# Attention and the cell of a two-block kernel in stages half a unit apart, with the cell's units in the order values, keys, queries

## The chip, the cores and the metric

The kernel runs on one core of one Trainium2 chip. What counts is the time of one execution on the device, in microseconds (us). The core has TensorE (matmuls), VectorE, ScalarE and GpSimd, each with its own list of instructions that it works off in order, and SyncE, which issues the transfers of weights. In the profile they are called PE, DVE, ACT, POOL and SP.

## What is computed

Two transformer blocks follow each other on 512 tokens of width 1024, in fp32. The change touches the mixer of the second block alone, which runs an mLSTM cell and a sliding-window attention on the same input:

```python
def token_mixer(h, w_in, ml_conv_w, ml_conv_b, ml_i_b, ml_f_b, ml_norm_g, attn_sinks, attn_norm_g, w_out):
    proj = h @ w_in
    qk_ml, v_ml, o_ml, gates, q_at, kv_at = jnp.split(proj, cuts, axis=-1)
    qk_ml = jax.nn.silu(causal_dwconv(qk_ml, ml_conv_w, ml_conv_b))
    q_ml, k_ml = ...                     # 4 heads of 128; k scaled by 128 ** -0.5
    i_pre = gates[..., :ML_H] + ml_i_b
    logf = jax.nn.log_sigmoid(gates[..., ML_H:] + ml_f_b)
    h_ml = rms_norm(mlstm_chunkwise(q_ml, k_ml, v_ml, i_pre, logf), ml_norm_g)
    h_ml = h_ml * jax.nn.sigmoid(o_ml)
    q_at, k_at, v_at = rope(q_at), rope(k_at), ...   # 8 heads of 64, 2 key/value groups
    o_at = rms_norm(sliding_window_attention(q_at, k_at, v_at, attn_sinks), attn_norm_g)
    return jnp.concatenate([h_ml, o_at], axis=-1) @ w_out
```

## The kernel before

**Units.** Each weight matrix is cut into units of up to 2048 columns per partition (1 MB), listed by `plan_units`. A unit goes through four steps. SyncE loads it to `raw`; ScalarE copies it, rounded, to `w_hi` (`split_hi`); GpSimd writes the rest to `w_lo` in four pieces (`split_lo`); TensorE multiplies (`project`). The activations too are held as `h_hi` and `h_lo`, so each product is three matmuls (hi·hi, lo·hi, hi·lo). A full unit is 48 matmuls of 512 columns, and `project(u, 0)` and `project(u, 1)` issue 24 each: a half. `raw`, `w_hi` and `w_lo` have two buffers each, so that the split of unit u+1 waits for the end of unit u−1. Results land in four PSUM banks `main0` to `main3`, which `evict` empties.

**Steps.** Whatever else has to be done (rotations, attention, cell) is a step with a name, placed by `plan_steps` ahead of a unit (`before`), after its first half (`mid`) or after its second (`end`). Every engine runs through the same units and steps in the same order and does its own part of each. TensorE: before, half 0, mid, half 1, end. ScalarE: before, the split of the next unit, eviction of the first half's banks, mid, eviction of the second half's, end. VectorE: before, eviction, mid, eviction, end. `by_rank` sorts the steps of one place by name, and those without a rank stay behind in the order in which they were added. The small matmuls of the steps use four more PSUM banks, A to D (`BANKS_OF`); each use waits until the last has been read (`aux_free`).

**The units of the second mixer.** `KV` and `QA0`, `QA1` (keys, values and queries of the attention), `GA` (gates of the cell), four `QK` (queries of the cell in tags 0 and 1, keys in tags 2 and 3), `V0`, `V1` (its values), `O0`, `O1` (its output gate), then `WO`, the output projection. A `QK` bank is evicted by a convolution: ScalarE takes the first tap (`Identity`), VectorE adds three, ScalarE does `Tanh`, and VectorE finishes the silu with a later eviction or step (`finish_silu`). The gates unit has two groups of 4 columns, each padded to 128, thus two jobs.

**Attention** has 8 blocks q (4 chunks of 128 tokens, 2 groups of heads). Step `att_scores`: TensorE writes scores to banks B and C; VectorE scales, masks and takes the maximum in `prob`; ScalarE takes four exponentials and one more for the sinks. Step `att_turn`: TensorE transposes the probabilities into B and C, ScalarE copies them to `prob_t`. Step `att_out`: TensorE multiplies with the values into D, VectorE divides by the sum. After every second block ScalarE squares, GpSimd takes the root and VectorE scales the chunk, in the same step. `prob`, `prob_t` and the small sums in `att` have one buffer. One block takes one unit.

**The cell.** `ml_gates` takes Abs, Exp and Ln of the forget gate on ScalarE, scans on VectorE, and four exponentials again on ScalarE. `ml_columns` transposes the result for all chunks. `k_turn` scales the key of a head on ScalarE, transposes it on TensorE and copies it on ScalarE. Then for each chunk c `ml_scores` and `ml_out`, and `join`, which transposes both halves of the result to feed `WO`.

## Time and profile before

| | us |
|---|---|
| median of 3 runs | 1898.7 (1897.71 to 1898.96) |
| profiled execution | 1899.32 |
| its span in the trace | 1897.5 |
| TensorE busy | 1704.9 (90%) |
| VectorE busy | 874.3 (46%) |
| ScalarE busy | 637.6 (34%) |
| GpSimd busy | 799.2 (42%) |

The span is what the trace covers; the time of an execution is some 1.8 us longer. In the timeline, a row gives the start of an instruction or of a group, its length, and in brackets how long the engine was idle ahead of it and which instruction released it. Matmuls overlap: one of 512 columns has a length of 0.39 us and the next starts 0.227 us later. The granted clock is that of TensorE, as a share of 2.4 GHz.

### The profile page before, as it was taken

What the parts mean: (1) busy time and instruction counts of PE and PEld (TensorE: products, weight loads), DVE (VectorE), ACT (ScalarE), POOL (GpSimd) and SP (SyncE); (2) the same over time, 40 slices, a digit from 0 to 9 for tenths busy, and PEclk for the clock granted to TensorE, in tenths of its full rate; (3) what the DMA queues carried; (4) which work ended last, traced back from release to release, by engine and by line L of the source; (5) the groups of instructions that cost most, each with busy time, mean ns of one, the idle gap of its engine ahead of it and who ended that gap; (6) DMA issues with size and microseconds to landing.
All of it is one profiled execution on the core that took longest, in us unless ns stands there. A gap on an engine that the chain in (4) does not pass through costs nothing.

```text
span 1897.5 us, 20659 instructions
## 1 busy us (share of the span) xinstructions
PE 1704.9 (90%) x7616; PEld 1368.1 (72%) x7616; DVE 874.3 (46%) x1153; ACT 637.6 (34%) x827; POOL 799.2 (42%) x639
## 2 busy tenths in 40 slices
PE   3988999999979997999999987788869699999995
PEld 1666788787857885788888856667757377888884
DVE  5536455544484344543343455552561655203424
ACT  3534434343223223431143222443222434324331
POOL 1263555455444553455445523232134145444441
PEclk7988999999989998999999988897879799999998
DMA  8111112122324541345534531111002033232221
GB/s 308 45 67 45 67 67 89 67 89 89 122 82 166 185 177 68 131 142 185 186 136 153 178 133 48 64 50 62 23 23 71 22 130 126 76 120 89 84 92 58
DMA packets 35234, 195.22 MB, mean 103 GB/s; under 512 B 3904, under 2 KB 4032, under 8 KB 19648
## 3 DMA queue, kind: packets, MB, share of 16 engines
q1 hardware_dynamic: 23616, 151.96, 22.3%
q10 hardware_dynamic: 11520, 41.95, 6.4%
q8 instruction: 62, 1.02, 0.2%
q14 instruction: 36, 0.29, 0.0%
HBM read 191.80 MB, written 2.10 MB: 102 GB/s over the span
## 4 chain that ended last, share of the span: by engine, by line
PE 70%; DVE 14%; ACT 6%; POOL 5%; issue 3%; DMA 1%; DVEq 0%; SPq 0%; ACTq 0%; POOLq 0%
PE main L717 54%; PE main L713 8%; POOL w_lo L561 4%; ACT w_hi L1018 2%; DVE rstd L1591 1%; PE auxB L741 1%; DVE tmp L1391 1%; DVE h_lo L1621 1%; DVE tmp L1531 1%; PE auxD L820 1%; DMA ada_first<-w_ada 1%; DVE x L1606 1%; DVE ysum L1605 1%; DVE tmp L1730 1%; PE auxD L733 1%
## 5 line engine op out<-in xcount | busy, mean ns | idle before, releaser
L561 POOL TENSOR_TENSOR w_lo<-raw,w_hi 128x512 fp32r<-128x512 f32 (+1 forms) x525 | 707.6, 1379 | 903.8 <-ACT w_hi L1018 903.6
L717 PE MATMUL main<-h_hi,w_hi 128*128 128x512 f32 (+1 forms) x1144 | 460.4, 402 | 44.5 <-POOL w_lo L561 16.9
L717 PE MATMUL main<-h_lo,w_hi 128*128 128x512 f32 (+1 forms) x1144 | 451.9, 395 | 0.0
L717 PE MATMUL main<-h_hi,w_lo 128*128 128x512 f32 (+1 forms) x1144 | 451.7, 395 | 0.0
L1018 ACT ACTIVATE w_hi<-raw 128x2048 fp32r<-128x2048 f32 (+3 forms) x136 | 249.3, 1833 | 261.2 <-PE main L717 222.4
L717 PEld LDWEIGHTS main<-h_hi,w_hi 128*128 128x128 f32 (+1 forms) x1144 | 218.0, 191 | 110.1 <-issue 27.7
L717 PEld LDWEIGHTS main<-h_hi,w_lo 128*128 128x128 f32 (+1 forms) x1144 | 217.5, 190 | 48.3 <-issue 1.0
L717 PEld LDWEIGHTS main<-h_lo,w_hi 128*128 128x128 f32 (+1 forms) x1144 | 218.5, 191 | 42.9
L1531 DVE SCALAR_TENSOR_TENSOR tmp<-main,par,tmp 128x511 f32<-128x511 f32 x88 | 65.9, 749 | 176.3 <-ACT tmp L1107 174.7
L1556 DVE SCALAR_TENSOR_TENSOR ada_acc<-ada_raw,cs,ada_acc 128x1024 f32<-128x1024 f32 x70 | 115.3, 1648 | 29.2 <-DMA ada_raw<-w_ada 21.3
L713 PE MATMUL main<-w_hi,h_hi 128*128 128x512 f32 (+1 forms) x256 | 105.6, 412 | 19.8 <-POOL w_lo L561 10.2
L713 PE MATMUL main<-w_hi,h_lo 128*128 128x512 f32 (+1 forms) x256 | 101.8, 397 | 0.0
L713 PE MATMUL main<-w_lo,h_hi 128*128 128x512 f32 (+1 forms) x256 | 101.5, 397 | 0.0
L717 PE MATMUL main<-f_hi,w_hi 128*128 128x512 f32 x256 | 100.0, 391 | 0.0
L717 PE MATMUL main<-f_hi,w_lo 128*128 128x512 f32 x256 | 99.7, 389 | 0.0
L717 PE MATMUL main<-f_lo,w_hi 128*128 128x512 f32 x256 | 99.6, 389 | 0.0
L1391 DVE SCALAR_TENSOR_TENSOR tmp<-main,half,tmp 128x511 f32<-128x511 f32 (+2 forms) x96 | 71.9, 748 | 48.0 <-ACT tmp L1028 45.5
L713 PEld LDWEIGHTS main<-w_hi,h_hi 128*128 128x128 f32 x256 | 52.0, 203 | 33.9 <-POOL w_lo L561 11.0
L717 PE MATMUL main<-g_hi,w_hi 128*128 128x512 f32 x176 | 68.7, 390 | 0.8 <-POOL w_lo L561 0.8
L717 PE MATMUL main<-g_lo,w_hi 128*128 128x512 f32 x176 | 68.5, 389 | 0.0
L717 PE MATMUL main<-g_hi,w_lo 128*128 128x512 f32 x176 | 68.5, 389 | 0.0
L1485 DVE TENSOR_TENSOR tmp<-tmp 128x512 f32<-128x512 f32 x32 | 24.7, 771 | 93.5 <-ACT f_hi L1079 93.5
(329 smaller groups left out, 2390.8 us busy)
## 6 DMA issues: line engine op xcount, KB each, us to landing
raw<-stream SPq DMA_DIRECT2D x119, 1024.0 KB, 4.9
ada_raw<-w_ada ACTq DMA_DIRECT2D x80, 512.0 KB, 4.2
ada_first<-w_ada SPq DMA_DIRECT2D x16, 512.0 KB, 6.8
raw<-stream SPq DMA_DIRECT2D x8, 768.0 KB, 4.1
raw<-stream SPq DMA_DIRECT2D x8, 640.0 KB, 3.8
x<-x_in SPq DMA_DIRECT2D x2, 2048.0 KB, 10.6
out<-x SPq DMA_DIRECT2D x8, 256.0 KB, 2.0
con<-consts SPq DMA_DIRECT2D x1, 486.0 KB, 3.7
```

The costliest lines, as they stand in the source:

```text
L561: ins = nc.gpsimd.tensor_tensor(w_lo[:, s, a:b], raw[:, s, a:b], w_hi[:, s, a:b], ALU.subtract)
L713: ins = nc.tensor.matmul(bank[:, 0:u.cols], a[:, ka_, chunk(t)], w[:, k, :], start=start, stop=stop)
L717: ins = nc.tensor.matmul(bank[0:n, :], w[:, k, col:col + n], a[:, ka_, :], start=start, stop=stop)
L733: ins = nc.tensor.matmul(aux["D"][:, :], ones, tmp[:, k % 2, :], start=(k == 0), stop=(k == KD - 1))
L741: ins = nc.tensor.matmul(bank[:, t:t + 1], acc[:, chunk(t)], ones[:, 0:1], start=True, stop=True)
L820: ins = nc.tensor.matmul(bank[:, HD * k:HD * (k + 1)], decay[:, k, :], xdt[:, 0, HD * k:HD * (k + 1)], start=True, stop=True)
L1018: run_act(w_hi[:, s, 0:k], raw[:, s, 0:k], ACT.Copy).then_inc(hi_done, 1)
L1391: ins = stt(acc[:, d:SEQ], bank[:, 0:SEQ - d], w[:, 3 - d:4 - d], acc[:, d:SEQ], ALU.mult, ALU.add)
L1485: link(tt(tmp[:, 2 + n % 2, :], tmp[:, n % 2, :], tmp[:, n % 2, :], ALU.mult))
L1531: link(stt(acc[:, d:SEQ], bank[:, 0:SEQ - d], wt, acc[:, d:SEQ], ALU.mult, ALU.add))
L1556: link(stt(acc, src, c, acc, ALU.mult, ALU.add))
L1591: link(nc.vector.reciprocal(rstd[:, :], rstd[:, :]))
```

## The change

- **Order of the units.** After `GA` come `V0`, `V1`, then the four `QK` units with the keys (tags 2, 3) ahead of the queries (0, 1), then `O0`, `O1`.
- **Gates in one job.** The second group of gates starts at column 32 of the first job, so that the unit has 36 columns and 24 matmuls. Both groups are evicted with two copies and two additions.
- **Attention** moves on by one block per half unit: `att_scores` q in the half `first + q`, `att_turn` two halves later, `att_out` three halves later, counted from `V0`'s first half. There are two buffers for the probabilities and for the turned ones (the second ones lie in `og`, which is written only later) and four for the sums. The norm becomes two steps, `att_square` and `att_norm`.
- **Gates' steps** are divided: `ml_gates` after `GA`, `ml_scan` in `V0`, `ml_exp` after `V0`, `ml_columns` in the middle of `V1`. `k_turn` moves to the halves of the second key unit and of the first query unit. `ml_scores` of chunk c stands in the half c counted from `O0`, `ml_out` one half later, the last ahead of `WO`.
- **Ranks.** Within one place the order is now rope_q, ml_columns, att_turn, att_out, att_scores, k_turn, ml_out, ml_scores, then the steps without a rank.
- `join` multiplies `hm` with the output gate one chunk at a time in place of all four first.

```diff
-    u += [Unit("GA", "w_in_2", 0, KD, [(GATES2, MH, P - MH), (GATES2 + MH, MH, P - MH)], "h")]
-    u += [Unit("QK", "w_in_2", 0, KD, [(256 * i, 256, 0)], "h", tag=i) for i in range(4)]
+    u += [Unit("GA", "w_in_2", 0, KD, [(GATES2, MH, 32 - MH), (GATES2 + MH, MH, 0)], "h")]
     u += [Unit(f"V{i}", "w_in_2", 4 * i, 4, [(2 * MW, MW, 0)], "h", ak0=4 * i, token_major=True,
                first=(i == 0), last=(i == 1)) for i in range(2)]
+    u += [Unit("QK", "w_in_2", 0, KD, [(256 * i, 256, 0)], "h", tag=i) for i in (2, 3, 0, 1)]
...
-    mid[at["GA"][0]] += [("rope_q", 0), ("rope_q", 1)]
-    end[at["GA"][0]] += [("rope_q", 2), ("rope_q", 3), ("ml_gates", 0)]
-    mid[at["QK"][1]] += [("ml_columns", 0)]
+    end[at["GA"][0]] += [("rope_q", 0), ("rope_q", 1), ("ml_gates", 0)]
+    mid[at["V0"][0]] += [("rope_q", 2), ("rope_q", 3), ("ml_scan", 0)]
+    end[at["V0"][0]] += [("ml_exp", 0)]
+    mid[at["V1"][0]] += [("ml_columns", 0)]
     for hd in range(MH):
-        (end, mid)[hd % 2][at["QK"][3] + (hd + 1) // 2].append(("k_turn", hd))
-    n = at["GA"][0]
+        slot(2 * at["QK"][1] + hd).append(("k_turn", hd))
+    end[at["QK"][3]] += [("silu_last", 0)]
+    first = 2 * at["V0"][0]
     for q in range(2 * TC):
-        end[n + q + 1].append(("att_out", q))
-    for q in range(2 * TC):
-        mid[n + q + 1].append(("att_turn", q))
-        end[n + q].append(("att_scores", q))
-    end[at["V1"][0]] += [("ml_scores", 0)]
-    mid[at["O0"][0]] += [("ml_out", 0), ("ml_scores", 1)]
-    end[at["O0"][0]] += [("ml_out", 1), ("ml_scores", 2)]
-    mid[at["O1"][0]] += [("ml_out", 2), ("ml_scores", 3)]
-    before[at["WO"][0]] += [("ml_out", 3)] + [("join", c) for c in range(TC)]
+        slot(first + q).append(("att_scores", q))
+        slot(first + q + 2).append(("att_turn", q))
+        slot(first + q + 3).append(("att_out", q))
+    for i in range(TC):
+        slot(first + 2 * i + 5).append(("att_square", i))
+        slot(first + 2 * i + 6).append(("att_norm", i))
+    for c in range(TC):
+        slot(2 * at["O0"][0] + c).append(("ml_scores", c))
+        (slot(2 * at["O0"][0] + c + 1) if c + 1 < TC else before[at["WO"][0]]).append(("ml_out", c))
+    before[at["WO"][0]] += [("join", c) for c in range(TC)]
...
-    rank = ["silu", "b_turn", "ssd_out", "ssd_scores", "xs_turn", "ssd_turn"]
+    rank = ["silu", "b_turn", "ssd_out", "ssd_scores", "xs_turn", "ssd_turn", "rope_q", "ml_columns", "att_turn", "att_out",
+            "att_scores", "k_turn", "ml_out", "ml_scores"]
...
+        probs = [prob[:, :, :], og[:, 0:2, :].rearrange("p a (j k) -> p (a j) k", k=2 * P)]
+        probs_t = [prob_t[:, :, :, :], og[:, 2:4, :].rearrange("p a (j r k) -> p (a j) r k", r=2, k=P)]
...
             def att_turn(q, n):
                 rs_ = 1 if q < 2 else 0
-                if q:
-                    read_by_pe(("att_out", q - 1), 0)
+                if q >= 2:
+                    read_by_pe(("att_out", q - 2), 0)
...
             def k_turn(hd, n):
-                act.wait_ge(conv_s, 24 + 4 + hd + 1)
+                act.wait_ge(conv_s, 24 + hd + 1)
                 link(run_act(qk[:, 4 + hd, :], qk[:, 4 + hd, :], ACT.Copy, scale=float(MD) ** -0.5))
                 act.sem_inc(kt_ready, 1)
...
             def att_scores(q, n):
                 g = q % 2
                 ks = slice(P, 2 * P) if q < 2 else slice(0, 2 * P)
-                kn = ks.stop - ks.start
+                pr, st = probs[q % 2], att[:, q % 4, :]
+                if q >= 2:
+                    full(("att_turn", q - 2), 1)
...
                 if c == 0:
                     finish_heads()
-                    for k in range(TC):
-                        stt(hm[:, k, :], og[:, k, :], 1.0, hm[:, k, :], ALU.add, ALU.mult).then_inc(ml_out, 1)
+                stt(hm[:, c, :], og[:, c, :], 1.0, hm[:, c, :], ALU.add, ALU.mult).then_inc(ml_out, 1)
```

How the lists of the engines stand now, at three places. In the names, `con` holds the identity for transposes, `auxA` to `auxD` are the banks A to D, and `kt_ready` counts scaled keys.

TensorE, behind the half in which the first key is transposed. Before, in the end of the last `QK` unit: key (auxA<-con,qk), output of a block (auxD), scores of the next one (auxB, auxC), next half.

```order
L906 MATMUL auxA<-con,qk 128x128 [waits kt_ready,conv_s,aux_freeA]
L906 MATMUL auxA<-con,qk 128x128 x3
L885 MATMUL auxD<-va,prob_t 128x64 [waits kv_ready,pt_ready,aux_freeD]
L885 MATMUL auxD<-va,prob_t 128x64 x7
L859 MATMUL auxB<-ka,qa 128x256 [waits aux_freeB,ka_ready,qa_ready]
L859 MATMUL auxB<-ka,qa 128x256
L859 MATMUL auxC<-ka,qa 128x256 [waits aux_freeC]
L859 MATMUL auxC<-ka,qa 128x256
L713 MATMUL main3<-w_hi,h_hi 128x512 [waits norm_lo,main_free3,norm_hi,lo_done]
```

Now, behind the first half of the second key unit: turn of block 4 (auxB, auxC), output of block 3 (auxD), scores of block 6 (auxB, auxC), then the key.

```order
L876 MATMUL auxB<-con,prob 128x128 [waits aux_freeB,sm_exp]
L876 MATMUL auxB<-con,prob 128x128 x3
L876 MATMUL auxC<-con,prob 128x128 [waits aux_freeC]
L876 MATMUL auxC<-con,prob 128x128 x3
L889 MATMUL auxD<-va,og 128x64 [waits kv_ready,pt_ready,aux_freeD]
L889 MATMUL auxD<-va,og 128x64 x7
L863 MATMUL auxB<-ka,qa 128x256 [waits aux_freeB,ka_ready,qa_ready]
L863 MATMUL auxB<-ka,qa 128x256
L863 MATMUL auxC<-ka,qa 128x256 [waits aux_freeC]
L863 MATMUL auxC<-ka,qa 128x256
L910 MATMUL auxA<-con,qk 128x128 [waits kt_ready,conv_s,aux_freeA]
L910 MATMUL auxA<-con,qk 128x128 x3
```

The turn and the scores of another block share banks B and C within one place, and the key stands behind the scores.

ScalarE, at the same place. Before: eviction of a `QK` bank (Identity, Tanh), scale and copy of the key, then the Square and the exponentials.

```order
L1028 ACTIVATE tmp<-main2,half 128x512 [waits act_chain,main_full2,conv_s]
L1030 ACTIVATE tmp<-tmp 128x512 [waits conv_d]
L1299 ACTIVATE qk<-qk 128x512 [waits conv_s]
L1303 ACTIVATE k_tok<-auxA 128x4x128 [waits act_chain,aux_fullA,col_ready]
L1283 ACTIVATE quant,att<-qa 128x512 [waits act_chain,at_rs,aux_fullA,at_raw]
L1262 ACTIVATE prob,att<-prob,att 128x256 [waits sm_max]
L1262 ACTIVATE prob,att<-prob,att 128x256 x3
L1263 ACTIVATE att<-att 128x4
L1018 ACTIVATE w_hi<-raw 128x2048 [waits main_full2,raw_in1]
```

Now: Square, split of the weights, eviction of a `QK` bank, the copies of block 4's turned probabilities, the exponentials of block 6, and then the scale and the copy of the key.

```order
L1287 ACTIVATE quant,att<-qa 128x512 [waits aux_fullA,at_raw]
L1023 ACTIVATE w_hi<-raw 128x2048 [waits main_full3,raw_in0]
L1033 ACTIVATE tmp<-main0,half 128x512 [waits main_full0,conv_s]
L1035 ACTIVATE tmp<-tmp 128x512 [waits conv_d]
L1279 ACTIVATE prob_t<-auxB 128x512 [waits aux_fullB,aux_fullD]
L1279 ACTIVATE prob_t<-auxC 128x512 [waits act_chain,aux_fullC]
L1270 ACTIVATE prob,att<-prob,att 128x256 [waits act_chain,sm_max]
L1270 ACTIVATE prob,att<-prob,att 128x256 x3
L1271 ACTIVATE att<-att 128x4
L1305 ACTIVATE qk<-qk 128x512 [waits conv_s]
L1309 ACTIVATE k_tok<-auxA 128x4x128 [waits act_chain,aux_fullA,col_ready]
```

The copies of the turn come behind the eviction and the scale of the key behind the exponentials.

ScalarE at the gates, before: four copies of rotated queries (qa<-auxA), the gates' Abs, Exp, Ln with their table loads, the gates' exponentials.

```order
L1018 ACTIVATE w_hi<-raw 128x2048 [waits main_full0,raw_in0]
L1254 ACTIVATE qa<-auxA 128x512 [waits aux_fullA]
L1254 ACTIVATE qa<-auxA 128x512 [waits act_chain,aux_fullA] x3
L1288 ACTIVATE v1<-k_tok 4x512 [waits act_chain,mg_x]
L1289 ACT_TABLE_LOAD
L1289 ACTIVATE v1<-v1 4x512 [waits act_chain]
L1290 ACT_TABLE_LOAD
L1290 ACTIVATE v1<-v1,con 4x512 [waits act_chain]
L1292 ACT_TABLE_LOAD
L1292 ACTIVATE quant<-v1 4x512 [waits mg_x]
```

Now two copies stand ahead of the gates and two behind them and behind a split of weights.

```order
L1023 ACTIVATE w_hi<-raw 128x2048 [waits main_full0,raw_in0]
L1261 ACTIVATE qa<-auxA 128x512 [waits aux_fullA]
L1261 ACTIVATE qa<-auxA 128x512 [waits act_chain,aux_fullA]
L1292 ACTIVATE v1<-k_tok 4x512 [waits act_chain,mg_x]
L1293 ACT_TABLE_LOAD
L1293 ACTIVATE v1<-v1 4x512 [waits act_chain]
L1294 ACT_TABLE_LOAD
L1294 ACTIVATE v1<-v1,con 4x512 [waits act_chain]
L1023 ACTIVATE w_hi<-raw 128x2048 [waits main_full1,raw_in1]
L1261 ACTIVATE qa<-auxA 128x512 [waits aux_fullA]
L1261 ACTIVATE qa<-auxA 128x512 [waits act_chain,aux_fullA]
```

The last two copies have moved behind the three functions of the gates and behind the split for `V1`.

## Rows read from the trace of the kernel before

**Rows 1.** Page, part 1: busy us of each engine, share of span, instructions
```profile
PE 1704.9 (90%) x7616; PEld 1368.1 (72%) x7616; DVE 874.3 (46%) x1153; ACT 637.6 (34%) x827; POOL 799.2 (42%) x639
```

**Rows 2.** Table by stretch: length, busy us by engine, clock, DMA share, GB/s
```profile
1187.47:1403.53 216.06, 180.04 (x870) 147.87 (x869) 104.78 (x221) 76.93 (x155) 52.72 (x50) 0.89 0.13 46
```

**Rows 3.** Chain that ended last: start us, length, engine, result, line, count
```profile
1187.64 5.44 PE main L717 x24
...
1219.01 7.09 PE main L717 x24
...
1255.67 5.92 PE main L717 x24
...
1306.27 1.73 PE auxD L885 x16
...
1424.95 0.77 PE main L717
```

**Rows 4.** Timeline of TensorE: start, length us, instruction, count [idle before <-releaser]
```profile
1217.89 0.69 PE L872 MATMUL auxB<-con,prob 128*128 128x128 f32 x2 [8.91 <-ACT att L1263]
...
1253.70 1.11 PE L872 MATMUL auxB<-con,prob 128*128 128x128 f32 x4 [3.71 <-ACT att L1263]
...
1271.76 0.66 PE L872 MATMUL auxB<-con,prob 128*128 128x128 f32 x4 [0.87 <-ACT att L1263]
...
1334.34 1.52 PE L913 MATMUL auxB<-qk 128*128 128x128 f32 x8 [1.91 <-DVEq L1749]
```

**Rows 5.** Timeline of TensorE: a turn's first bank, a block's scores, full clock
```profile
1299.31 0.60 PE L872 MATMUL auxB<-con,prob 128*128 128x128 f32 x4
...
1307.93 1.13 PE L859 MATMUL auxB<-ka,qa 64*128 64x256 f32 x4
...
1308.90 1.02 PE L859 MATMUL auxC<-ka,qa 64*128 64x256 f32 x4
```

**Rows 6.** Timeline of ScalarE, eviction of a projection, bank copy, scale of a key
```profile
1261.67 0.78 ACT L1028 ACTIVATE tmp<-main,half 128x512 f32<-128x512 f32 x1 [1.22 <-PE main L717]
...
1264.89 0.63 ACT L1030 ACTIVATE tmp<-tmp 128x512 f32<-128x512 f32 x1 [2.44 <-DVEq L1395]
...
1300.41 0.60 ACT L1271 ACTIVATE prob_t<-auxB 128x512 f32<-128x512 f32 x1 [0.24 <-ACT k_tok L1303]
...
1301.98 0.63 ACT L1299 ACTIVATE qk<-qk 128x512 f32<-128x512 f32 x1 [0.18 <-ACT prob_t L1271]
```

**Rows 7.** Timeline, one block's softmax: mask, first exponential, split of weights
```profile
1309.10 0.69 DVE L1746 SCALAR_TENSOR_TENSOR prob<-auxB,con 128x512 f32<-128x512 f32 x1 [0.56 <-PE auxB L859]
...
1312.52 0.51 ACT L1262 ACTIVATE prob<-prob,att 128x256 f32<-128x256 f32 x1 [5.55 <-DVE att L1753]
...
1314.60 1.90 ACT L1018 ACTIVATE w_hi<-raw 128x2048 fp32r<-128x2048 f32 x1
```

**Rows 8.** Timeline of VectorE and ScalarE: rotations of queries, gates' steps
```profile
1189.02 0.28 DVE L1515 TENSOR_TENSOR hm<-tmp 128x128 f32<-128x128 f32 x1
...
1191.09 1.38 DVE L1515 TENSOR_TENSOR hm<-tmp 128x128 f32<-128x128 f32 x1
...
1203.10 0.63 ACT L1288 ACTIVATE v<-k_tok 4x512 f32<-4x512 f32 x1 [0.25 <-DVEq L1777]
...
1207.74 0.68 DVE L1780 SCALAR_TENSOR_TENSOR k_tok<-k_tok,v 4x512 f32<-4x512 f32 x1 [4.73 <-ACT v L1290]
...
1213.89 0.63 ACT L1292 ACTIVATE quant<-v 4x512 f32<-4x512 f32 x1 [4.89 <-DVE v L1789]
...
1216.10 0.40 ACT L1262 ACTIVATE prob<-prob,att 128x128 f32<-128x128 f32 x1
```

**Rows 9.** Timeline: last matmuls of two cell chunks, VectorE's last step between
```profile
1350.38 0.71 PE L943 MATMUL auxC<-tmp,k_tok 128*128 128x129 f32 x4 [0.51 <-DVEq L1834]
...
1360.11 0.70 DVE L1824 TENSOR_TENSOR tmp<-v,qcol 128x516 f32<-128x516 f32 x1 [0.25 <-DVE tmp L1819]
...
1402.74 0.79 PE L943 MATMUL auxC<-tmp,k_tok 128*128 128x129 f32 x4 [0.51 <-DVEq L1834]
```

More of the change, by code:

```diff
@@ L623, in join @@
                                             ALU.subtract).then_inc(jn_lo, 1)
-            stages = {"seg_rows": seg_rows_, "ssd_scores": ssd_scores, "ssd_out": ssd_out, "att_out": att_out,
+            stages = {"seg_rows": seg_rows_, "ssd_scores": ssd_scores, "ssd_out": ssd_out, "att_square": att_square,
                       "ml_out": ml_out_, "join": join}
@@ L872, in att_turn @@
                             ins = nc.tensor.transpose(bank[:, 2 * P * j + P * r:2 * P * j + P * (r + 1)],
[L873 removed]
+                                                      probs[q % 2][:, 2 * b + j, chunk(r)], ident)
                     ins.then_inc(full, 1)
@@ L884, in att_out_ @@
                             continue
-                        ins = nc.tensor.matmul(bank[:, AD * j:AD * (j + 1)], prob_t[:, j, r, :],
+                        ins = nc.tensor.matmul(bank[:, AD * j:AD * (j + 1)], probs_t[q % 2][:, j, r, :],
                                                va[:, i - 1 + r, AD * g:AD * (g + 1)], start=(r == 0 or i == 0), stop=(r == 1))
@@ L1274, in att_turn, with att_square @@
                     act.sem_inc(pt_ready, 1)
[L1276 to L1284 removed]
+            def att_square(i, n):
+                act.wait_ge(at_raw, 2 * i + 2)
+                read_by_pe(("ml_columns", 0), 0)
+                run_act(quant[:, :], qa[:, i, :, :].rearrange("p t d -> p (t d)"), ACT.Square,
+                        accum_out=att[:, i % 4, 25:26]).then_inc(at_sq, 1)
             def ml_gates(i, n):
@@ L1290, in ml_gates, with ml_exp @@
                 run_act(row_e, row_e, ACT.Ln, bias=ones[0:MH, 0:1]).then_inc(mg_e, 1)
+            def ml_exp(i, n):
                 act.wait_ge(mg_x, 2)
@@ L1320, in _ @@
                       "b_turn": b_turn, "ssd_scores": ssd_scores, "ssd_norm": ssd_norm, "ssd_out": ssd_out, "ssd_turn": ssd_turn, "window": window,
-                      "rope_k": rope_k, "rope_q": rope_q, "att_scores": att_scores, "att_turn": att_turn, "att_out": att_out,
-                      "ml_gates": ml_gates, "k_turn": k_turn, "ml_scores": ml_scores, "join": join}
+                      "rope_k": rope_k, "rope_q": rope_q, "att_scores": att_scores, "att_turn": att_turn, "att_square": att_square,
+                      "ml_gates": ml_gates, "ml_exp": ml_exp, "k_turn": k_turn, "ml_scores": ml_scores, "join": join}
             count = {}
```

78 lines of the change are left out of this document (38 added, 40 removed).

## The prediction

> **What bounds the kernel now.** The page gives TensorE 90% of the span, so I looked for the stretch where it is not fed [rows 1]. The part that the change rewrites runs from the first gate matmul, at 1187.5, to the first matmul of WO, at 1424.95 [rows 3]: 237.5 us. Up to the end of the cell, at 1403.5, the mean granted clock is 0.89 [rows 2]. In it stand 18 stretches of 24 projection matmuls. At the full clock one takes 5.44 us [rows 3], 5.45 on the mean of 24 starts; call it a half (half of a weight unit). Eighteen are 98 us. Between them come small fp32 matmuls (scores, transposes, outputs, cell), some 59 us at the full clock, and 21.4 us from the last cell matmul (1403.5, [rows 9]) to WO. The rest is idle time and time lost to the clock. Idle pieces before an instruction of TensorE were 8.91, 3.71, 0.87, 1.91 us among others [rows 4]; all of them up to 1403.5, summed over the timeline of this stretch, are 36 us. In each the releaser is ScalarE or VectorE: a softmax or a scaled key not yet there. After the longer ones the granted clock was at its lower level (1.2 GHz) for a while: the half from 1219.0 took 7.09 us, that from 1255.7 5.92 [rows 3], and the two transposes at 1253.7 have 1.11 a bank where those at 1271.8 have 0.66 [rows 4]. Up to 1403.5 a mean of 0.89 is 22% of 216 us at the lower level, 47 us; some 12 of those were idle, so 35 us of work ran at half speed and lost about 18.
>
> So what counts is: fewer matmuls, less waiting, fewer falls of the clock.
>
> **The gates.** One job of 24 matmuls in place of two: −5.45 us, all on TensorE's path. Its weights are 288 columns in place of 2048, so in the half before VectorE's rotations no longer run beside GpSimd's split of them, and the last rotation ends before the next split begins at about 1189.7; in the old order it took 1.38 us a piece beside that split against 0.28 a moment earlier [rows 8]. That brings the gates' first step on VectorE from 1195.2 to about 1193.1, the end of their matmuls, and the memsets' end to 1197.4. The Trainium skill (GPSIMD Engine Reference, 1. Specifications) says that GpSimd's SBUF interfaces are shared with VectorE and contend with instructions that have two SBUF inputs; by it the rotations speed up as I take it, without it this paragraph's shift would be 2.1 us smaller, and the silu steps, which also have two SBUF inputs, may take longer beside a split.
>
> **New wait 1, the first V half (H0).** ScalarE now runs the gates' Abs, Exp, Ln with two table loads (1203.10 to 1207.74, when VectorE goes on with the result: 4.6 us [rows 8]) and then the split of V1's weights (1.90 us, [rows 7]) ahead of the copy of rope_q 2. TensorE has one bank for those transposes, so rope_q 3 waits: H0 ends at 1200.4, ScalarE is there at 1197.5 + 4.6 + 1.9 = 1204.0, copy 0.6; the transposes start at 1204.7. About 3.7 us idle. H0 with scores 0 takes 11.3, H1 with scores 1 6.5: 1212.9.
>
> **New wait 2, V1's first half (H2).** The scans run on VectorE (6.1 us, 1207.74 to 1213.89, where ScalarE takes over [rows 8]) only after block 0's mask, then block 1's, then ScalarE's exponentials, then ml_exp (1213.89 to 1216.10, 2.2 us [rows 8]): mg_s at about 1221.0, where TensorE asks at 1218.3. 2.7 idle. Behind it ScalarE must first empty two V banks, which wait for ml_columns, before it copies the turned block 0; scores 2 wait for that bank, 2.4 us more. H2 takes 14.6, H3 9.1: 1236.6.
>
> **New wait 3, each key or query half with a block (H4 to H9).** This is the point on which the sum rests. In one half now stand: turn of block q−2 (banks B, C), output of q−3 (D), scores of q (B, C again). From the end E of the half's matmuls, ScalarE does Identity (0.78), waits for VectorE's three convolution steps, does Tanh (ends 3.85 after its start, [rows 6]: 1261.67 to 1265.52), and only then copies bank B (0.60). So B is free at E+4.65. TensorE has done its transposes (0.8, [rows 5]) and the output (1.73 [rows 3]) at E+2.45: 2.2 us idle in each half. Before, the scores stood a half later than the turn and nothing waited. Then 1.9 us of scores (1307.93, 1308.90 [rows 5]): next half at E+6.6, 12.2 us per half. The split of weights (1.90) that stands ahead of the eviction on ScalarE adds 1.0 in H4, and 2.0 in H6, where the Square of att_square is ahead of it too.
>
> **New wait 4, the key transposes.** They come after the scores of the same half in each engine's list. On ScalarE the scale of the key (0.63 [rows 6]) comes behind the exponentials of the block just scored. From TensorE's first score matmul (1307.93) to VectorE's mask (1309.10), the first exponential (1312.52) and the split that follows the last one (1314.60) [rows 5, 7] are 6.7 us; the scale ends at +7.4, the transposes can start at +7.7. TensorE is there at +1.9: 5.8 us idle, in H6 and in H7. In H8 and H9 no scores stand, only the turn copies and the scale: idle 3.6 us each, and again 12.2 per half.
>
> Sum at the full clock: H4 13.15, H5 12.2, H6 20.5, H7 18.5, H8 and H9 12.2 each, from 1236.6 to 1325.4. H10 has output 7 only (7.2), H11 nothing (5.45): 1338.0.
>
> **The cell.** H12 with scores 0 takes 7.75: 1345.8. Then one chunk per half. VectorE sets the pace: from the end of a chunk's last matmul (1351.1) to the end of its work for the next (1360.11 + 0.70) are 9.7 us [rows 9], then 3.1 of matmuls: 12.8 a chunk, and TensorE needs 12.6, so the two are level. Attention no longer stands between them: before, three chunks took 52.4 (1351.1 to 1403.5). First chunk done at 1355.3; three more, 38.4, to 1393.7. The last one has no half beside it: where 1.8 us were idle before it, now about 6. The gating of hm by chunk, in place of four first, brings GpSimd's first h_lo forward by 1.7, but VectorE's three steps a chunk are then as long as GpSimd's two: I take 0.3 off 21.4. WO at 1414.8. At the full clock all along the stretch takes 227.3 us against 237.5, −10.1.
>
> **The clock.** No row shows it for the new order. Falls are to be expected where TensorE waits: H2, H4, H6 (twice), H7 (once, perhaps twice), H8, H9, in part H5, two of four cell chunks, some 10 places. One fall cost from 0.5 us (1255.7) to 1.65 us (1219.0) in the half alone [rows 3], and with the small matmuls about 2.6 on the mean of before's seven (18/7). Bounds: 5 to 26 us. I take 1.8 a place, near the 1.65, since part of the slowed matmuls lie ahead of a wait that they only shorten: 18.5. −10.1 + 18.5 = +8.4 us. On the profiled execution's 1899.3 that is 1907.7; the median lies 0.6 lower: 1907.
>
> In other words: waits rise from 36 to some 54 us (+18), the job of the gates gives 5.45, and the clock costs what it did.
>
> **Rivals.** *The clock holds* better, because the idle pieces are shorter and even (no 8.9 any more) and the cell loses attention's gaps: a loss of 5 us in place of 18.5, so −10.1 + 5: 1894, and down to 1889 at no loss. Faster. It decides from a loss below 6.3 us on. For it: 0.87 us idle left the transposes behind it at 0.66 a bank. Against it: behind 1.91 us eight matmuls of 128 columns took 1.52 us, where four take 0.60 [rows 4, 5]. The Trainium skill (TensorE: Matmul & The Clock Gate, HAM oscillation — how this bites in real kernels) says that idle gaps between bursts bring the gate back down on each round; by it the loss is nearer my upper bound. *In between*, a loss of 6.3 to 14 us: 1895 to 1902.5, not told from no change. *The waits on ScalarE are not there* as I read them, because the copies find room: then waits 3 and 4 (2.2 x 4, 2 x 5.8, 2 x 3.6, 3.0) go, 30 us, and the kernel ends at 1860 to 1885, which is what attention in half-unit stages would give if it did what it says. Against it stand the lists, in which the copy follows the Tanh and the scale follows the exponentials. *Worse*: each fall costs 2.6 or more: 1915 and above.
>
> **How the numbers follow.** Forecast 1902.5 to 1916 with chance 0.53; clock holds 0.17; in between 0.18; waits not there 0.08; worse 0.04. About 0.2% (3.8 us) is what a measurement of this kernel tells from no change. Faster 0.25, same 0.18, slower 0.57. The range leaves out the waits' rival and the worst case, and reaches into that of the clock: 1889 to 1917.
>
> **What would show it.** In the new profile: idle before the second pair of rope_q transposes near 4 us, released by ScalarE; before the scores in the key halves near 2 us, released by ScalarE's prob_t copy; before the key transposes near 5.8, 5.8, 3.6, 3.6, released by the scale; cell chunks of about 13 us; the stretch from the first gate matmul to WO 246 us, with a mean clock of 0.83 to 0.88. A stretch under 230 us would refute it: then either the clock was up or the copies were not late.

## The result, and the profile after

| | before | changed |
|---|---|---|
| median (range) | 1898.96 us (1897.71 to 1901.73) | 1907.25 us (1905.93 to 1910.54) |
| ratio, 95% interval | | 1.0046 [1.0035, 1.0057] |
| span of the profiled execution | 1897.5 us | 1908.7 us |
| first gate matmul to first matmul of WO | 237.5 us | 247.2 us |

The change made the kernel 0.46% slower, 8.3 us by the medians; 1907.0 had been forecast. A second measurement of the changed kernel gave 1907.33 us, 1.0037 [1.0023, 1.0051].

The page of the changed kernel (engines, then the granted clock in 40 slices); [rows 1] has the row of TensorE before:

```profile
PE 1701.4 (89%) x7592; PEld 1364.2 (71%) x7592; DVE 873.7 (46%) x1155; ACT 635.7 (33%) x827; POOL 793.4 (42%) x636
...
PEclk7988999999989998999999988887979799999998
```

Busy time from the first gate matmul to WO, the changed kernel and then the kernel before. Columns: window, length, busy us of PE, PEld, DVE, ACT, POOL, granted clock, DMA share, GB/s.

```profile
1189.96:1437.21 247.25, 184.36 (x877) 149.08 (x876) 117.44 (x240) 83.18 (x164) 65.09 (x60) 0.83 0.11 39
```
```profile
1187.47:1424.95 237.48, 188.20 (x902) 153.41 (x900) 117.71 (x244) 83.79 (x164) 64.05 (x61) 0.86 0.12 42
```

TensorE runs fewer matmuls (877 against 902), is busy for 3.8 us less, and takes 9.8 us more: where it worked before it now waits. The sums of TensorE's waits over this stretch say for whom. Before (line waited at, releaser, us in total, times, longest):

```profile
PE auxB L872 <- ACT att L1263: 13.5, 3, 8.9
PE auxA L906 <- ACTq L1300: 9.0, 3, 5.0
PE auxA L955 <- DVE hm L1874: 7.2, 1, 7.2
```

And after:

```profile
PE auxA L910 <- ACTq L1306: 18.3, 4, 5.5
PE auxB L863 <- ACTq L1281: 13.3, 5, 3.7
PE auxA L960 <- DVE hm L1887: 11.4, 4, 7.3
PE auxA L847 <- ACTq L1262: 4.0, 2, 3.3
PE auxC L922 <- DVEq L1860: 3.9, 3, 2.0
```

The waits for the softmax (L1263, 13.5 us) are gone. In their place stand 13.3 us before scores (L863, for ScalarE's copy of the bank), and those before the keys' transposes (L910, for ScalarE's scaling) have doubled from 9.0 to 18.3 us. 4.0 us stand before rotated queries, and the join waits 11.4 us for `hm` in place of 7.2. The single waits, from TensorE's timeline of the changed kernel (start, us, then the idle time before it and its releaser); [rows 4] has those of before:

```profile
1206.88 0.66 PE L847 MATMUL auxA<-con,hm 128*128 128x128 f32 x4 [3.30 <-ACTq L1262]
...
1223.85 0.66 PE L897 MATMUL auxA<-con,quant 128*128 128x128 f32 x4 [1.25 <-ACT quant L1301]
...
1228.75 2.04 PE L863 MATMUL auxB<-ka,qa 64*128 64x256 f32 x4 [2.01 <-ACTq L1281]
...
1254.03 2.04 PE L863 MATMUL auxB<-ka,qa 64*128 64x256 f32 x4 [3.74 <-ACTq L1281]
...
1270.38 1.10 PE L863 MATMUL auxB<-ka,qa 64*128 64x256 f32 x4 [2.02 <-ACTq L1281]
...
1284.00 2.04 PE L863 MATMUL auxB<-ka,qa 64*128 64x256 f32 x4 [3.39 <-ACTq L1281]
...
1293.22 1.09 PE L910 MATMUL auxA<-con,qk 128*128 128x128 f32 x4 [5.47 <-ACTq L1306]
...
1341.67 1.09 PE L910 MATMUL auxA<-con,qk 128*128 128x128 f32 x4 [3.69 <-ACTq L1306]
```

Read the duration together with the wait: scores behind 3.74 or 3.39 us take 2.04 us, at the lower clock (1.2 GHz), those at 1270.38, behind 2.02, take 1.10. At 1228.75, where two waits of 1.25 and 2.01 us stand close together, it is 2.04 again; the granted clock from 1226 to 1232 us was 0.50. What ScalarE does meanwhile, in the half whose scores start at 1284.00:

```profile
1277.69 1.90 ACT L1023 ACTIVATE w_hi<-raw 128x2048 fp32r<-128x2048 f32 x1
1279.49 0.76 ACT L1033 ACTIVATE tmp<-main,half 128x512 f32<-128x512 f32 x1
1282.70 0.63 ACT L1035 ACTIVATE tmp<-tmp 128x512 f32<-128x512 f32 x1 [2.44 <-DVEq L1401]
1283.23 0.58 ACT L1279 ACTIVATE prob_t<-auxB 128x512 f32<-128x512 f32 x1
...
1290.34 0.51 ACT L1270 ACTIVATE prob<-prob,att 128x256 f32<-128x256 f32 x1 [5.75 <-DVE att L1764]
...
1292.42 0.61 ACT L1305 ACTIVATE qk<-qk 128x512 f32<-128x512 f32 x1
```

The copy that frees the bank of the scores stands behind the split of weights, the Identity, a wait for VectorE's convolution (2.44) and the Tanh; the key's scaling (L1305) stands behind the exponentials. ScalarE is idle for 5.75 us between, although the key's values were there: the last silu step that VectorE does before these 5.75 us ended at 1278.7.

### The profile page after: what moved, and what is told of

Read it like the earlier page. It is cut to its first block, busy times and chain, and to the rows that moved or that the text cites. A ratio compares the mean times of both kernels' runs of the same rounds, so it can differ in the third digit from the quotient of the medians.

```text
span 1908.7 us, 20614 instructions
## 1 busy us (share of the span) xinstructions
PE 1701.4 (89%) x7592; PEld 1364.2 (71%) x7592; DVE 873.7 (46%) x1155; ACT 635.7 (33%) x827; POOL 793.4 (42%) x636
## 4 chain that ended last, share of the span: by engine, by line
PE 71%; DVE 14%; ACT 5%; POOL 5%; issue 3%; DMA 1%; DVEq 0%; SPq 0%; ACTq 0%; POOLq 0%
PE main L721 56%; PE main L717 7%; POOL w_lo L567 4%; ACT w_hi L1023 2%; DVE rstd L1600 1%; PE auxB L745 1%; DVE tmp L1397 1%; DVE h_lo L1630 1%; DVE tmp L1540 1%; PE auxD L824 1%; DMA ada_first<-w_ada 1%; PE auxD L737 1%; DVE x L1615 1%; DVE ysum L1614 1%; DVE tmp L1739 1%
## 5 line engine op out<-in xcount | busy, mean ns | idle before, releaser
L567 POOL TENSOR_TENSOR w_lo<-raw,w_hi 128x512 fp32r<-128x512 f32 (+1 forms) x522 | 700.2, 1372 | 869.9 <-ACT w_hi L1023 869.7
L721 PE MATMUL main<-h_hi,w_hi 128*128 128x512 f32 (+2 forms) x1136 | 458.8, 404 | 42.9 <-POOL w_lo L567 16.9
L721 PE MATMUL main<-h_lo,w_hi 128*128 128x512 f32 (+2 forms) x1136 | 450.0, 396 | 0.0
L721 PE MATMUL main<-h_hi,w_lo 128*128 128x512 f32 (+2 forms) x1136 | 449.7, 396 | 0.0
L721 PEld LDWEIGHTS main<-h_hi,w_hi 128*128 128x128 f32 (+2 forms) x1136 | 216.9, 191 | 109.5 <-issue 26.5
L721 PEld LDWEIGHTS main<-h_hi,w_lo 128*128 128x128 f32 (+2 forms) x1136 | 216.2, 190 | 48.8 <-issue 0.9
L721 PEld LDWEIGHTS main<-h_lo,w_hi 128*128 128x128 f32 (+2 forms) x1136 | 217.3, 191 | 43.6
L1565 DVE SCALAR_TENSOR_TENSOR ada_acc<-ada_raw,cs,ada_acc 128x1024 f32<-128x1024 f32 x70 | 116.1, 1658 | 28.9 <-DMA ada_raw<-w_ada 21.1
```

What stands on the lines that cost most here:

```text
L567: ins = nc.gpsimd.tensor_tensor(w_lo[:, s, a:b], raw[:, s, a:b], w_hi[:, s, a:b], ALU.subtract)
L721: ins = nc.tensor.matmul(bank[0:n, :], w[:, k, col:col + n], a[:, ka_, :], start=start, stop=stop)
L1565: link(stt(acc, src, c, acc, ALU.mult, ALU.add))
```

## The experiments

The stretch is from the first gate matmul to the first of WO in the profiled execution (for "gates alone", where queries are turned ahead of the gates, from those transposes on). Each ratio is against the kernel before, measured beside it.

| kernel | median us | ratio, 95% interval | stretch us |
|---|---|---|---|
| changed, again | 1907.3 | 1.0037 [1.0023, 1.0051] | 247.0 |
| gates alone (from before) | 1897.6 | 0.9994 [0.9984, 1.0003] | 235.3 |
| changed, gates in two jobs | 1912.2 | 1.0069 [1.0055, 1.0083] | 250.7 |
| key before scores | 1903.9 | 1.0020 [1.0011, 1.0030] | 241.9 |
| copy before eviction | 1906.3 | 1.0035 [1.0023, 1.0047] | 242.0 |
| both of these | 1902.0 | 1.0015 [1.0006, 1.0025] | 241.9 |
| copies and scaling first | 1878.8 | 0.9889 [0.9874, 0.9904] | 218.1 |
| filled waits | 1904.5 | 1.0024 [1.0015, 1.0033] | 243.1 |
| first, with queries and join | 1882.5 | 0.9918 [0.9904, 0.9932] | 220.8 |
| ... and next scaling early | 1880.2 | 0.9903 [0.9888, 0.9918] | 218.8 |
| first, join, key's copy early | 1871.2 | 0.9854 [0.9838, 0.9870] | 211.9 |
| ... and split behind the Tanh | 1881.1 | 0.9901 [0.9885, 0.9918] | 220.7 |

### Is the stretch the whole of it?

> The changed kernel itself, unchanged, profiled once more. In its first profile the stretch that the change rewrites is 9.7 us longer than before, but it also begins 2.5 us later (first gate matmul at 1190.0 against 1187.5), although nothing ahead of it was changed; the medians differ by 8.3. If the 2.5 us are variation from one execution to the next: the gates begin anywhere between 1186.5 and 1190.5 here, and the stretch is again 246 to 248 us. If the change reaches ahead of the gates (weights of the next units, loads): they begin within 0.3 us of 1190.0 again.

The gates began at 1187.95 us, 2.0 earlier than in the first profile, and the stretch was 247.0 us again. So the 2.5 us ahead of the gates are variation between executions; the change costs its 9.8 us (9.6 here) inside the stretch, measured against one profile of the kernel before. Which halves ran at the lower clock differed: in the first profile seven halves of projection took 6.6 to 8.0 us, in this one eight (that from 1270.3 us too, and the four behind the keys took 7.6, 7.5, 7.3 and 6.9 us).

### The gates

```diff
-    u += [Unit("GA", "w_in_2", 0, KD, [(GATES2, MH, P - MH), (GATES2 + MH, MH, P - MH)], "h")]
+    u += [Unit("GA", "w_in_2", 0, KD, [(GATES2, MH, 32 - MH), (GATES2 + MH, MH, 0)], "h")]
...
```

This, with its eviction, alone put into the kernel before:

> The kernel before, with one part of the change alone: the two gate jobs of 24 matmuls are one, with both gates in one bank. My theory: one half, 5.45 us, comes off TensorE's path and nothing waits for it: 1893.5, 5.4 below the kernel before (3 to 8, as the clock may move by some us either way). Rival, the matmuls taken away are replaced by a wait for the gates' softplus or the rotations: 1898 to 1900.

It brought 1.1 us by the ratio (at most 3), not 5.4. (With one job, the steps after the first half now come ahead of the gate matmuls, hence the wait of 2.16 us in the first row.) TensorE's timeline of that kernel, and two steps of VectorE's:

```profile
1190.78 0.66 PE L843 MATMUL auxA<-con,hm 128*128 128x128 f32 x4 [2.16 <-ACTq L1255]
...
1216.16 0.69 PE L872 MATMUL auxB<-con,prob 128*128 128x128 f32 x2 [10.57 <-ACT att L1263]
```
```profile
1205.89 0.68 DVE L1783 SCALAR_TENSOR_TENSOR k_tok<-k_tok,v 4x512 f32<-4x512 f32 x1 [4.73 <-ACT v L1290]
...
1212.04 0.42 DVE L1749 SCALAR_TENSOR_TENSOR prob<-auxB,con 128x256 f32<-128x256 f32 x1
```

The old wait of 8.91 us [rows 4] grew to 10.57. In the kernel before, block 0's mask stands on VectorE behind the gates' scans, so the first turned block comes at the end of softplus, scans and softmax (1216.2 against 1217.9), whatever TensorE saves ahead of it. The rival held (1898 to 1900; 1897.6 measured). The other way round, the gates' second job given back to the changed kernel:

> The changed kernel with its gates in two jobs of 24 matmuls again, as in the kernel before. What the single job brings in the new order. The gates' softplus and scans start later by 5.5 us then, and stand ahead of nothing that TensorE needs before the columns of the cell in H2. If all 5.45 us lie on TensorE's path there: 1912 to 1913. If it is as in the kernel before, where the single job alone brought about 1 to 2 us because ScalarE and VectorE were what TensorE waited for next: 1908 to 1910, with shorter waits before the rotated queries and the columns. I take the first to be likelier, 1911 to 1913, as the wait that swallowed it in the kernel before (8.9 us for block 0's softmax) is not there.

1912.2 us, as expected: 4.4 to 6 us by the ratios, 3.5 to 3.7 in the stretch. The waits before rotated queries and columns fell from 3.30 and 1.25 to 1.95 and 0.21. In the new order, where the mask precedes the scans, most of the job is on the path. The same edit is worth some 1 us in one order and 3.5 to 6 in the other.

### The two kinds of wait, one by one and together

Key before scores:

```diff
-            "att_scores", "k_turn", "ml_out", "ml_scores"]
+            "k_turn", "att_scores", "ml_out", "ml_scores"]
```

> The changed kernel, with the key's scaling and transposes ahead of the scores of the same half in every engine's list. My theory: the key transposes waited (5.47 us in each of the two halves that also hold scores) because ScalarE's scaling stands behind the exponentials of the block just scored. In the new order the scaling follows the copy of the turned block, so the transposes wait some 1 to 2 us, and those two halves shrink by 3 to 5 us each; the scores' wait (3.4 and 2.1) goes in part too. Time 1897 to 1900 against the changed kernel's 1907.3, so level with the kernel before. Rival, the waits are not what the time hangs on (another wait behind takes the place of each): 1905 to 1908, with the half's length as before.

Copy before eviction (ScalarE; the same for the second half of a unit):

```diff
+            def run_first(steps):
+                run([s for s in steps if s[0] == "att_turn"])
+
+            def rest(steps):
+                return [s for s in sorted(steps, key=act_order) if s[0] != "att_turn"]
...
                     split_hi(units[u.n + 1])
+                run_first(mid[u.n])
                 if u.last:
                     for t in range(u.n_jobs // 2):
                         evict(u, t)
-                run(sorted(mid[u.n], key=act_order))
+                run(rest(mid[u.n]))
...
```

> The changed kernel, with ScalarE's copy of the turned probabilities ahead of the eviction (Identity, wait for VectorE's convolution, Tanh) in each half; the split of the next weights stays ahead of both. My theory: the scores of TensorE wait 2.0 to 3.7 us in H2 and in H4 to H7 because the bank is copied out behind the Tanh. That wait goes; the Tanh comes 0.7 us later. 8 to 12 us less than the changed kernel: 1895 to 1899. Rival, ScalarE as a whole is late in these halves, so that the order of its work does not matter: scaled keys and exponentials are late by what the scores are early, within 3 us of the changed kernel's 1907.3.

Both:

> The changed kernel with the two reorderings together that brought 5 and 2 us when alone: the key's scaling and transposes ahead of the scores in every engine's list, and ScalarE's copies of the turned block ahead of the eviction. Scaling and split stay where they were: the split of weights ahead of the copies, the scaling behind the Tanh. The version with copies, scaling and key transposes all first gave 30 us. If two waits in series on one engine are the whole story, both together give most of it: 1880 to 1888. If the scaling behind the Tanh is what is left (Identity, convolution, Tanh and scaling end 5.7 us after the half where TensorE needs the key after 2 to 3), the key waits of 3.7 us stay in all four places and the sum is 8 to 14 us: 1893 to 1899. I hold the second likelier.

Measured by the medians: 3.3 us, 1 us and 5.3 us below the changed kernel. The 1 us is not clear of noise: by the ratios it is 0.4 to 2.1, and the stretch in the table is of that version's fastest execution. The key's wait in the timeline of the first, the second and the version with both:

```profile
1281.57 1.09 PE L910 MATMUL auxA<-con,qk 128*128 128x128 f32 x4 [3.66 <-ACTq L1306]
```
```profile
1282.53 1.09 PE L910 MATMUL auxA<-con,qk 128*128 128x128 f32 x4 [9.69 <-ACTq L1306]
```
```profile
1276.37 1.08 PE L910 MATMUL auxA<-con,qk 128*128 128x128 f32 x4 [7.58 <-ACTq L1306]
```

With the copy early, the scores no longer waited (0.6 us in place of 3.4), and the key, later in the list, waited 9.7 in place of 5.5: the time was handed on, as the rival of that run said. With the scaling ahead of the exponentials 3.7 remained in all four places, since it still followed Identity, convolution and Tanh; I had expected 1 to 2. Both together fell short of my 8 to 14 as well: the keys waited 7.58, 4.20, 4.20 and 4.19 us there, and the scores next to nothing.

The waits are only half of this result. Up to the end of the cell all waits of TensorE sum to 47.9 us in the changed kernel, and to 38.2, 42.6 and 36.4 us in these three; the stretch fell by 5.3 us each time. With both edits 11.5 us of waiting went, and 6 came back as slower matmuls: eight halves ran at 6.9 to 8.2 us, where the first profile of the changed kernel has seven at 6.6 to 8.0. Waits as long as before's 35.8 us, with less work, thus still gave a slower kernel than before.

Next, copies and scaling ahead of split and eviction, and TensorE's key transposes right behind the turn:

```diff
+            def key_early(steps):
+                keys_ = [s for s in steps if s[0] == "k_turn"]
+                turns = [s for s in steps if s[0] == "att_turn"]
+                return turns + keys_ + [s for s in steps if s not in keys_ + turns]
...
+            def run_first(steps):
+                for name, hd in steps:
+                    if name == "k_turn":
+                        k_scale(hd)
+                run([s for s in steps if s[0] == "att_turn"])
...
+                run_first(mid[u.n])
                 if 0 < u.n < len(units) - 1:
                     split_hi(units[u.n + 1])
...
```

> The changed kernel; in each half ScalarE scales the key and copies the turned probabilities first, ahead of the split of weights and the eviction, and TensorE turns the key right behind the probabilities. My theory, that the order inside the half and not the stage of half a unit costs the time: both kinds of wait (scores 2.0 to 3.7 us in five places, keys 5.5, 5.5, 3.7, 3.7) shrink to under 1 us, a key or query half with scores takes 10.5 to 11 us, and the clock gives back a part: 25 to 40 us less, 1868 to 1882, below both kernels. Rival, the softmax chain over VectorE and ScalarE is as long as the half and sets its length whatever the order: 1895 to 1905.

28.4 us below the changed kernel, 1.1% below the kernel before, and inside the range of the theory. The keys' waits, which were 5.5, 5.5, 3.7, 3.7, are these two and none:

```profile
1268.82 0.63 PE L910 MATMUL auxA<-con,qk 128*128 128x128 f32 x4 [0.77 <-ACTq L1311]
...
1284.27 1.09 PE L910 MATMUL auxA<-con,qk 128*128 128x128 f32 x4 [4.59 <-ACTq L1311]
```

All waits up to the end of the cell sum to 21.3 us in place of 47.9: 26.6 of the 29 us that the stretch lost. Stages half a unit apart were thus not what made the kernel slower. ScalarE's list for one half was in the wrong order for them: what TensorE needs next stood behind what it needs a half later. Which of the three moves in this version carries how much was not tried one by one, and neither was the same order of ScalarE's list in the kernel before; how much the stages themselves bring is open.

### The clock

```diff
                 bank, full = take(("k_turn", hd), 0)
+                for _ in range(20 if hd < 2 else 12):
+                    nc.tensor.matmul(bank[:, :], h_hi[:, 0, 0:P], h_hi[:, 0, :], start=True, stop=True)
                 pe.wait_ge(conv_s, 24 + hd + 1)
```

> The changed kernel, with extra matmuls of 512 columns that TensorE runs into a bank which is overwritten right after, just ahead of its wait for a scaled key: 20 of them (4.5 us) before the first two keys' waits, 12 (2.7 us) before the other two. No result changes. They fit inside the waits of 5.5, 5.5, 3.7 and 3.7 us, so they can only matter through TensorE's clock. My theory, that each of these waits also costs the clock behind it: the transposes behind them take 0.6 instead of 1.1 us, the halves behind them 5.5 to 5.7 instead of 6.7 to 7.1, together 6 to 9 us: 1899 to 1902. Rival, the clock behind the waits is of no account, since ScalarE's chain sets when the next wait ends: 1905 to 1909, the halves shorter but the waits behind them longer.

```profile
1284.02 6.41 PE L908 MATMUL auxA<-h_hi 128*128 128x512 f32 x20
1290.27 0.60 PE L912 MATMUL auxA<-con,qk 128*128 128x128 f32 x4
...
1319.36 2.99 PE L908 MATMUL auxA<-h_hi 128*128 128x512 f32 x12
1323.25 0.63 PE L912 MATMUL auxA<-con,qk 128*128 128x128 f32 x4 [0.90 <-ACTq L1308]
```

2.8 us less by the medians, 2.5 to 4.2 by the ratios, 4 in the stretch, with more work on TensorE. From their 24 starts the four halves behind the keys took 5.6 us each in place of 6.96, 6.94, 6.76 and 6.59 (in the second profile of the changed kernel 7.63, 7.53, 7.25 and 6.86), and the transposes 0.60 in place of 1.09: 1.7 us for each fall avoided, 6.9 in all against the first profile, 2.2 and 8.9 against the second. Part went back: 20 fillers took 6.4 and 6.6 us where the wait was 5.5, and two halves of the cell ran at 7.3 us in this execution. So the clock behind a wait costs by itself, 1.7 to 2.2 us where the forecast took 1.8; the kernel's time came out between the two expectations.

### Towards a better version

> The changed kernel with three edits together: copies, scaling and key transposes first in each half (1878.8 when alone), all four rotated query chunks turned before the gates' softplus, and the four gatings of hm first in the join, as before. Theory: the wait of 3.3 us in H0 goes, and a part of it comes back at the columns in H2; the join is 0.9 shorter. 2 to 5 us less: 1874 to 1877. Rival, the softplus chain is delayed by what the queries gain and sets the time in H2: 1878 to 1880.

The queries' part is this edit:

```diff
-    end[at["GA"][0]] += [("rope_q", 0), ("rope_q", 1), ("ml_gates", 0)]
-    mid[at["V0"][0]] += [("rope_q", 2), ("rope_q", 3), ("ml_scan", 0)]
+    end[at["GA"][0]] += [("rope_q", c) for c in range(TC)] + [("ml_gates", 0)]
+    mid[at["V0"][0]] += [("ml_scan", 0)]
```

and the join's:

```diff
                     finish_heads()
-                stt(hm[:, c, :], og[:, c, :], 1.0, hm[:, c, :], ALU.add, ALU.mult).then_inc(ml_out, 1)
+                    for k in range(TC):
+                        stt(hm[:, k, :], og[:, k, :], 1.0, hm[:, k, :], ALU.add, ALU.mult).then_inc(ml_out, 1)
```

The join went from 22.3 to 21.4 us, as expected, but the version was 3.7 us slower than the one with copies and scaling first (1878.8). The wait of 3.3 us in H0 was gone, and this stood before the columns:

```profile
1221.88 0.68 PE L897 MATMUL auxA<-con,quant 128*128 128x128 f32 x4 [4.72 <-ACT quant L1306]
```

In the version without that edit TensorE turned these columns at 1221.63 (without a wait). The last of the exponentials behind the scans, which frees them, ended 34.4 us behind the first gate matmul there and 34.5 us here: turning the queries earlier did not bring it forward. The one long wait also slowed what follows (columns 1.86 us in place of 1.05, scores 2.07 for 1.13). The rival was right, and by more than it said. Then, on top of these edits, the scaling of the next key behind the Tanh:

```diff
-                for name, hd in steps:
-                    if name == "k_turn":
-                        k_scale(hd)
+                if ("k_turn", 0) in steps:
+                    k_scale(0)
                 run([s for s in steps if s[0] == "att_turn"])
+
+            def scale_next(steps):
+                for name, hd in steps:
+                    if name == "k_turn" and hd + 1 < MH:
+                        k_scale(hd + 1)
...
                     for t in range(u.n_jobs // 2):
                         evict(u, t)
+                scale_next(mid[u.n])
                 run(rest(mid[u.n]))
```

> As the last one, and ScalarE scales the next key right behind the Tanh of a place, ahead of the exponentials of the block just scored, in place of one place later. With the copies first, TensorE still waited 4.6 us for the second key, whose values had been there 14 us before, behind the exponentials on ScalarE. Theory: this wait goes to below 1 us, and the transposes, output, scores and half behind it run at the full clock (there 1.1, 3.5, 4.0 and 7.9 us in place of 0.6, 1.9, 2.1 and 5.7): 8 to 11 us less, 1863 to 1868. Rival, the softmax chain takes the place of the key: 3 us less at most, 1872 to 1875.

```profile
1286.51 0.76 PE L910 MATMUL auxA<-con,qk 128*128 128x128 f32 x4 [3.69 <-ACTq L1317]
```

This brought 2.3 us, within the 3 us of the rival. The wait went only from 4.62 to 3.69 and had another releaser: L1317 frees the bank that the first key's transposes fill, behind the same exponentials. The scaling was done at 1279.8. So that copy was moved ahead too, and the queries went back:

```diff
-                return [s for s in sorted(steps, key=act_order) if s[0] != "att_turn"]
+                steps = sorted(steps, key=act_order)
+                return [s for s in steps if s[0] == "k_turn"] + [s for s in steps if s[0] not in ("att_turn", "k_turn")]
```

> The version with copies, scaling and key transposes first (1878.8), with three edits more: the next key's scaling and the copy of the turned key stand behind the Tanh, ahead of the exponentials, and the four gatings of hm come first in the join. The queries' transposes stay where the change put them. Theory: the 4.6 us before the second key (3.7 when only the scaling was moved, since the bank was then still held by the first key's copy) go, a wait of 2 to 3 us comes before the scores behind it, whose bank waits for copies behind the same exponentials; the join gives 0.9. Together 3 to 7 us: 1872 to 1876. Rival, the exponentials are the bound there and only the join counts: 1877 to 1878.5.

```profile
1266.57 0.63 PE L910 MATMUL auxA<-con,qk 128*128 128x128 f32 x4 [0.73 <-ACTq L1311]
...
1281.20 2.04 PE L863 MATMUL auxB<-ka,qa 64*128 64x256 f32 x4 [1.64 <-ACTq L1286]
```

1871.2 us, 1.46% [1.30, 1.62] faster than the kernel before, 36 us below the changed kernel: the best version here, 7.6 us below the one with copies and scaling first (3 to 7 had been expected). The second key no longer waits; the scores behind it do, 1.64 us. Last, the split of weights behind the Tanh:

```diff
-                if 0 < u.n < len(units) - 1:
+                if 0 < u.n < len(units) - 1 and u.name != "QK":
                     split_hi(units[u.n + 1])
...
                     evict(u, t)
+                if u.name == "QK":
+                    split_hi(units[u.n + 1])
```

> As the last one, and in the four key and query units ScalarE splits the next unit's weights (1.9 us) behind the Tanh, in place of ahead of the eviction. Theory: the eviction, with it VectorE's mask and the exponentials, comes 1.9 us earlier in each of these units, while ScalarE is idle for 4 us behind the Tanh anyway: the 2.2 us before the scores of H5 and the wait behind the second key shrink, 2 to 5 us less than the last one. Rival, GpSimd's low part of the weights then comes too late for TensorE (it starts behind the split), and what is gained goes into a wait before the projections: level or 2 us slower.

```profile
1305.66 0.50 PE L721 MATMUL main<-h_hi,w_hi 128*128 128x512 f32 x1 [1.31 <-POOL w_lo L567]
```

The rival, and by more than it said: the projections now wait for GpSimd's low part, here 1.31 us and 4.11 us before O0, seven halves run at the lower clock in place of four, and the version loses 10 us. So in these units the split of weights belongs ahead of the eviction, though behind the copies.

## Why the prediction was right, and where it was not

Stretch by stretch, the forecast at the full clock and what the first profile shows. H0 to H3 are the halves of V0 and V1, H4 to H11 those of the keys and queries; a half ends where the next one's matmuls start.

| | forecast, full clock | measured | difference |
|---|---|---|---|
| gates, H0 to H3 | 49.1 | 52.9 | 3.8 |
| H4 to H7 | 64.4 | 71.6 | 7.2 |
| H8, H9 | 24.4 | 28.0 | 3.6 |
| H10, H11 | 12.6 | 13.8 | 1.2 |
| cell | 55.7 | 58.7 | 3.0 |
| to WO | 21.1 | 22.3 | 1.2 |

The differences sum to 20.0 us; the forecast had put 18.5 for the clock, and what stands below on the waits, the cell and the join is in them too. 246 us were forecast for the stretch, 247.2 measured; the mean clock up to WO is 0.83, at the lower edge of what was named.

**Waits 1 to 4** stood where they had been forecast, and all but one near their size: 3.30 for 3.7; 1.25 and 2.01 for 2.7 and 2.4 (the columns' wait was less than half of the forecast); scores 3.74, 2.02, 3.39, 2.10 for 3.2, 2.2, 4.2, 2.2; keys 5.47, 5.47, 3.69, 3.69 for 5.8, 5.8, 3.6, 3.6; all with the releasers named. What missed is the recap in its last line on the sum: waits up to the end of the cell did not rise to 54 us but from 35.8 to 47.9. The waits which the paragraphs themselves list come to 45.4; the 54 was not their sum. The recap would have given 12.5 us, the sum stood at 8.4, and the sum was used.

**The clock.** The size was right, the places were not. Up to the end of the cell the stretch grew by 8.9 us (216.06 to 224.98), waiting by 12.1; so working time fell by 3.2, of which 5.45 is the job removed. That leaves 2.3 us more lost at the lower clock than before, an estimate of some 20 in place of 18. But seven halves of projection, not ten places, were slow (6.6 to 8.0 us). For the cell two places had been counted: its halves all ran at 5.6 us, and one fall came, in the last chunk. There, behind a wait of 2.77 us, the granted clock was 0.50 from 1407.2 us to the chunk's end; in the kernel before it was 0.98 in the last chunk. The Trainium skill (TensorE: Matmul & The Clock Gate, HAM oscillation — how this bites in real kernels), by which gaps between bursts bring the gate down on each round, agrees with the four halves behind the keys' waits of 5.5 and 3.7 us, which were slow in a row (6.96, 6.94, 6.76, 6.59). In the cell, waits of 0.5 to 2.0 us between bursts left the halves at 5.6 in both profiles of this kernel; with the waits filled, two took 7.3.

**The gates.** "All on TensorE's path" is nearly so in the new order (3.5 to 6 us), and would have been wrong by 4 us in the old one.

**The cell** was mis-sized: 13.2 and 14.2 us per chunk for 12.8, then 14.2 to the last one's end, so the three took 41.6 for 38.4. The clock of the last chunk is part of it. Another reason, worth 1.1 us, shows in the chunk that ends at 1400.7. Its step on the cell's state, VectorE:

```profile
1386.61 1.79 DVE L1855 TENSOR_TENSOR cell<-cell,decb 128x516 f32<-128x516 f32 x1 [0.37 <-PE auxC L948]
```

against GpSimd:

```profile
1382.43 5.42 POOL L567 TENSOR_TENSOR w_lo<-raw,w_hi 128x512 fp32r<-128x512 f32 x4 [2.61 <-ACT w_hi L1023]
```

The other three took 0.70, and TensorE's next wait for VectorE was 2.0 us in place of 0.9. In the kernel before the same step took 0.70 all four times. The rotations, the other way, ran at 0.28 each, as forecast, where one took 1.38 [rows 8]. I had counted this effect for the rotations and not for the cell; the Trainium skill (GPSIMD Engine Reference, 1. Specifications) has a rule that covers both, two SBUF inputs on VectorE beside GpSimd.

**The join** was mis-sized with the wrong sign: +0.9 in place of −0.3. TensorE waits 7.3 and then three times 1.37 us for hm; with the four gatings first it is 21.4 again (in four versions).

**Luck.** The stages had their sizes from the rows, and that earned the range. That 1907.0 came so close to 1907.25 is luck: listed waits that were somewhat shorter (41.1 us for 45.4), fewer slow halves, a longer cell and a longer join cancelled.

**Rivals.** That the clock would hold, in full or in part, and that the waits were not there, fell. The last gave 1860 to 1885 for stages that do what they say; with ScalarE's list mended they came to 1878.8 and 1871.2.

## What to carry to other kernels

When stages are moved closer together, write out for one stage, engine by engine, what the bound engine asks for next, and put that first in the helpers' lists; here the order within the stages was worth 28 us. Waits on one helper stand in series: what is taken from one can turn up in the next (the key's 5.5 us became 9.7), so follow the time to its new releaser before calling an edit useless (3.3, 1 and 5.3 us in part, 28.4 with all). And count the clock with the waits: shorter waits that still bring it down give back only a part. What a removed job is worth depends on the wait behind it: find the chain that ends that wait first.

## What had not been expected

Waits of 11.5 us could be taken away and only 5.3 us gained, as the matmuls behind those that were left ran slower. Turning the queries earlier cost time. And one execution differs from another ahead of any change: the gates began between 1184.8 and 1190.0 us over these profiles, so a difference of 2 us has to be read inside the stretch.
